# The first half of each output projection's first block, issued inside the last steps of the attention

**Trace summary.** How to read it: one execution, slowest core, us unless ns; L and a number is a source line. 1 busy time by engine, 2 the same in 40 slices (tenths; PEclk the granted TensorE clock), 3 DMA queues, 4 the chain that set the end, 5 groups by cost and what they waited for, 6 DMA issues and landing times.

```text
span 1262.2 us, 16174 instructions
## 1 busy us (share of the span) xinstructions
PE 1229.8 (97%) x5838; PEld 1020.2 (81%) x5838; DVE 944.0 (75%) x1060; ACT 841.1 (67%) x853; POOL 235.0 (19%) x118
## 2 busy tenths in 40 slices
PE   6999999999999997999999999999999999999996
PEld 5888888888888886888888888888888888888885
DVE  5697553333454556999889889889889989889896
ACT  5537554444367655777777777777777777777775
POOL 5572255555434210200000000000000000000010
PEclk9999999999999988999999999999999999999998
DMA  7443469655434209899999999999999999999990
GB/s 273 159 167 118 155 246 305 212 200 184 165 120 167 103 1 379 307 424 422 404 382 365 400 394 344 408 389 349 415 383 350 408 385 376 382 374 358 409 366 36
DMA packets 55245, 371.80 MB, mean 295 GB/s; under 512 B 6512, under 2 KB 6784, under 8 KB 12800
## 3 DMA queue, kind: packets, MB, share of 16 engines
q1 hardware_dynamic: 51968, 359.21, 74.5%
q0 software_dynamic: 3168, 11.54, 2.2%
q10 hardware_dynamic: 32, 0.02, 0.0%
HBM read 355.52 MB, written 15.20 MB: 294 GB/s over the span
## 4 chain that ended last, share of the span: by engine, by line
PE 93%; ACT 3%; DVE 2%; issue 1%; DMA 0%; POOL 0%; SPq 0%; ACTq 0%; DVEq 0%
PE ps L1465 28%; PE ps L1467 28%; PE ps L1466 28%; PE ps L1608 2%; PE ps L1780 2%; ACT w_hi L535 1%; PE ps L1618 1%; PE ps L1571 1%; PE ps L1488 1%; PE ps L1754 0%; PE ps L1632 0%; PE ps L1631 0%; ACT x_hi L568 0%; PE ps L1630 0%; PE ps L1670 0%
## 5 line engine op out<-in xcount | busy, mean ns | idle before, releaser
L1167 DVE TENSOR_TENSOR w_lo<-raw,w_hi 128x2048 fp32r<-128x2048 f32 x261 | 594.9, 2291 | 70.2 <-ACT w_hi L766 69.8
L766 ACT ACTIVATE w_hi<-raw 128x2048 fp32r<-128x2048 f32 x261 | 499.0, 1919 | 74.2 <-PE ps L1467 73.9
L1465 PE MATMUL ps<-w_hi,x_hi 128*128 128x512 f32 x1152 | 459.0, 398 | 4.0 <-POOL w_lo L1361 2.3
L1467 PE MATMUL ps<-w_hi,x_lo 128*128 128x512 f32 x1152 | 451.5, 392 | 0.0
L1466 PE MATMUL ps<-w_lo,x_hi 128*128 128x512 f32 x1152 | 450.7, 391 | 0.0
L1465 PEld LDWEIGHTS ps<-w_hi,x_hi 128*128 128x128 f32 x1152 | 217.9, 189 | 47.7 <-issue 3.1
L1467 PEld LDWEIGHTS ps<-w_hi,x_lo 128*128 128x128 f32 x1152 | 217.5, 189 | 46.7
L1466 PEld LDWEIGHTS ps<-w_lo,x_hi 128*128 128x128 f32 x1152 | 218.2, 189 | 43.4
L1361 POOL TENSOR_TENSOR w_lo<-raw,w_hi 128x640 fp32r<-128x640 f32 (+2 forms) x70 | 176.8, 2529 | 254.2 <-ACT w_hi L535 254.1
L879 DVE TENSOR_TENSOR w_lo<-raw,w_hi 128x1408 fp32r<-128x1408 f32 (+3 forms) x73 | 134.0, 1843 | 108.7 <-ACT w_hi L535 108.7
L535 ACT ACTIVATE w_hi<-raw 128x2048 fp32r<-128x2048 f32 (+2 forms) x73 | 133.9, 1851 | 62.3 <-PE ps L1467 39.6
(11 more groups left out here) (205 smaller groups left out, 757.6 us busy)
## 6 DMA issues: line engine op xcount, KB each, us to landing
raw<-moe_stream SPq DMA_DIRECT2D x264, 1024.0 KB, 7.5
raw<-pre_stream SPq DMA_DIRECT2D x67, 1024.0 KB, 4.9
xs<-y_sb SPq DMA_DIRECT2D x16, 512.0 KB, 8.6
xhat<-xs POOLq DMA_DIRECT2D x7, 512.0 KB, 13.0
ys<-y_sb POOLq DMA_DIRECT2D x7, 512.0 KB, 8.7
h<-x SPq DMA_DIRECT2D x1, 1024.0 KB, 4.8
out<-xhat SPq DMA_DIRECT2D x4, 256.0 KB, 3.3
cst<-consts SPq DMA_DIRECT2D x1, 600.0 KB, 9.0
```

Source lines behind the costliest of these rows:

```text
L766: nc.scalar.activation(w_hi[:, (PRE + m) % SPLIT, :], raw_at(s, UNIT), ACT.Copy).then_inc(hi_made, 1)
L1167: nc.vector.tensor_tensor(w_lo[:, i, :], raw_at(s, UNIT), w_hi[:, i, :].bitcast(F32), ALU.subtract).then_inc(lo_made_dve, 1)
L1465: pe.matmul(dst, xh, wh, start=first, stop=False)
L1467: return pe.matmul(dst, xl, wh, start=False, stop=last)
```

**Old kernel.**

- time, median of 3 runs: 1262.31 us (1260.92 to 1262.86)
- the profiled execution: its own time, its span: 1264.02 us, 1262.2 us
- granted TensorE clock, mean: 0.989
- busy: TensorE, VectorE, ScalarE, GpSimd: 97%, 75%, 67%, 19%
- the chain of work that ended last: TensorE 93%, ScalarE 3%, VectorE 2%, issue 1%

**Task.**

```python
h = h + mixer_a(rms_norm(h, a_norm[i]), a_w_in[i], a_w_out[i], cos, sin)
...
h = h + mixer_b(rms_norm(h, b_norm[j]), b_w_q[j], b_w_out[j], k_sh, v_sh, f_sh)
...
# both mixers end in
return o @ w_out        # 256 x 1024 by 1024 x 1024
```

**Change tried.** The body of the loop over one token tile becomes a function, `project_tile`. For the two blocks 8 and 17, unit 0 is left out of `project`; its tile 0 is issued in attention step 17, behind the turning of the last head's probabilities, and its tile 1 in step 18, behind the last head's value product, with the count of `used`.

```diff
+            def project_tile(b, i, t, wh, wl, s=None):
+
+                for k in range(KC // 2):
+                    c = i * KC // 2 + k
+                    if s is not None and t == 0:
+                        pe.wait_ge(spread_lo, KC * s + c + 1)
+                    cols = slice(k * HALF, (k + 1) * HALF)
+                    toks = slice(t * P, (t + 1) * P)
+                    mm = mm3(ps[:, bank_of(b, t), 0:HALF], x_hi[:, c, toks], x_lo[:, c, toks],
+                             wh[:, cols], wl[:, cols], c == 0, c == KC - 1)
+                return mm
...
                 for i, u in enumerate(us):
+                    if b in (B_OUT_A[0], B_OUT_B[0]) and i == 0:
+
+                        continue
                     wh, wl = split_of(u)
                     for t in range(T):
...
+                        mm = project_tile(b, i, t, wh, wl, s)
...
             def attention(k):
+                out_block = (B_OUT_A, B_OUT_B)[k][0]
...
                         mm.then_inc(probs_turned, 1)
+                        if m == HEADS - 1:
+
+                            wh, wl = split_of(units_of(out_block)[0])
+                            project_tile(out_block, 0, 0, wh, wl, (SPREAD_A, SPREAD_B)[k])
                     m = n - PV_LAG
...
                                   start=False, stop=True).then_inc(pv_done, 1)
+                        if m == HEADS - 1:
+                            project_tile(out_block, 0, 1, wh, wl).then_inc(used, 1)
                     if spread_round(n) is not None:
                         spread((SPREAD_A, SPREAD_B)[k], [spread_round(n)])
```

More of the change, by code:

```diff
@@ L1535, in project @@
                 us = units_of(b)
-                chunks = KC // len(us)
                 for i, u in enumerate(us):
+                    if b in (B_OUT_A[0], B_OUT_B[0]) and i == 0:
+                        continue
                     wh, wl = split_of(u)
                     for t in range(T):
[L1540 to L1547, removed]
+                        mm = project_tile(b, i, t, wh, wl, s)
                         if i == len(us) - 1 and t == 0:
```

**Outcome.** The edit saved 0.6% of the run time.

| | before | after |
|---|---|---|
| time, median of 4 runs | 1262.09 us (1260.92 to 1262.86) | 1254.56 us (1253.28 to 1255.31) |
| the profiled execution: its own time, its span | 1264.02 us, 1262.2 us | 1254.33 us, 1252.5 us |
| granted TensorE clock, mean | 0.989 | 0.993 |
| TensorE busy | 97% | 98% |

The kernel became faster: 0.994 of the time before, 95% interval 0.9929 to 0.9952, or 7.5 us.

A forecast was written before the change was run, and what follows sets the result against it. TensorE, busy for 97% of the span, was taken as the bound. Gains of 3.8 us in A and 5.0 us in B make 8.8, less about 4 if the clock falls; forecast 1254.5 us, range 1251.5 to 1259.

The forecast's parts named there:

- two waits: End of attention A: last value product waits for ScalarE's copy until 134.49, last transposition of head outputs until 135.97.
- 3.8 us for layer A: End of attention A: last transposition at 139.5, where before the first unit ended at 143.3; 3.8 us gained.
- 5.0 us for layer B: End of attention B: second unit starts at 461.2 instead of 466.2, 5.0 us gained, with the clock at full.
- the clock to stay at full: Both attention ends: dense matmuls stand where TensorE idled before its clock fell, so the clock is kept at full.
- the two terms' 8.8: Gains at the ends of attentions A and B, 3.8 and 5.0 us; half-clock time eats about 4 if the clock falls.
- the two cases: Clock kept at full, 8.8 us gained; or clock falls all the same and half-clock time eats about 4 us of it.
- everything behind to move up: Behind the projections: evictions, normalisation, routing and the weight ring's reload hang on the projections' ends and move up with them.
- the last head comes out later: End of attention: the last head comes out some 1.5 us later.
- The split of the next weight unit: Behind the last head: a weight split comes later with that head, which is some 1.5 us later.
- The last chunk of x: Ahead of the projection's second unit: later with the last head, ready about 1 us before the unit wants it.
- Its way to slower: Held-back value products delay splits and loads, TensorE runs dry in the second unit, clock falls: 1265 us; slower 0.03.

**Why the prediction was right.**

It said 1254.5 us, in 1251.5 to 1259; 1254.56 us was measured. The main cause of the gain: the output projection's first 24 matmuls now fill the time in which TensorE stood waiting at the end of each attention, and because they fill it, TensorE's clock no longer falls ahead of the projection. "The tail" below is the stretch from the last transposition of probabilities in an attention until the projection behind it has done 72 matmuls. By the traces it went from 22.48 to 18.67 us in layer A and from 23.95 to 18.67 us in layer B. Six useless matmuls per layer, put into the same holes of the kernel before, with nothing moved, brought it from 1261.8 to 1258.2 us; their trace shows the held-up operations at the same times as before and the clock at full. So about half of the 7.5 us is clock (3.6 us by the times; 1.56 us in A and 2.84 us in B by the traces) and the rest is waits filled (3.7 us by the times; 2.25 and 2.44 us by the traces). The traces' shares add up to more than the times give, and one execution of each kernel does not settle a difference of about 1 us.

Point by point:

- The prediction took two waits at the kernel's longest chain for the holes to fill: 1.07 us ahead of the last head's product with the values, which waits for ScalarE's copy behind a weight split of 1.91 us, and 0.59 us ahead of the transposition of the last head's output. Borne out: both are gone in the trace of after. With both halves of the unit issued behind the last head's value product, so that the first wait is open again, the kernel took 1257.8 us.
- It summed up 3.8 us for layer A: the traces give 3.81. The first twelve matmuls were put at 132.2 to 134.9 and ran from 131.20 to 134.04, in a trace that runs 0.9 us earlier; the projection's second unit was to start at 139.5 and started at 138.45, again with that 0.9.
- It summed up 5.0 us for layer B: the two traces give 5.28, but other executions give less, and this is the term that was mis-sized. The profile before has an execution in which the clock stayed at half for some 6.8 us in B; it took 1264.02 us, longer than every timed execution of that kernel (1260.67 to 1262.86). In the kernel with the change in layer A alone, whose layer B was as before, the clock stayed at half for some 3.4 us, and the tail was 1.25 us shorter, 4.03 us above the 18.67 of after. That kernel took 1258.0 us, 3.8 us less than before; the whole change took it to 1254.6, which leaves 3.4 to 3.7 us for B. One profile was taken for the usual length of the half-clock stretch.
- It expected the clock to stay at full, as dense matmuls stand where TensorE idled: borne out, 1.00 in every window of both tails. It also said that about 4 us of the two terms' 8.8 would be lost if the clock fell all the same, and its number, 7.8 us below the 1262.3 us of before, lies between the two cases. The measured 7.5 us came about in another way, with the clock kept and B's term too large. That the number was met to 0.1 us is luck.
- It expected everything behind to move up: from layer B's tail to the end of the run it is 785.0 us before and 785.3 after, and 298.96 and 298.93 between the tails. As predicted, the last head comes out later, by 1.3 us from the last transposition of probabilities (3.78 us before, 5.09 after). The split of the next weight unit, which was put down as later with it, starts 2.9 us later (5.13 and 8.07 us). The last chunk of x was to be ready about 1 us before it is wanted: VectorE is done with it at 139.58, and the second unit's matmuls on that chunk start at 140.60. None of this shows as a wait of TensorE; a cost of less than 1 us behind the tails is not excluded, since that last stretch took 784.1 to 785.3 us in six traces of different kernels with the same code there.
- Its way to slower, TensorE running dry in the second unit, did not come. The second unit's first matmuls follow every 0.23 us.

The Trainium skill, in "TensorE: Matmul & The Clock Gate", Part 1 (The HAM clock gate), says of the matmuls at the lower clock at a kernel's start that their number is run-variable for one and the same kernel. Here the same is seen in the middle of a kernel: of the matmuls at the start of layer B's projection, whose code was unchanged, twelve took 0.63 us or more in the kernel before and seven in the kernel with the change in layer A alone, where those at full clock took 0.39.

Not settled by the times: the place of the second twelve matmuls. With the first twelve alone moved the kernel took 1255.1 us, inside the scatter of 1254.6; only the traces set them apart, by 0.86 us a layer.

**What to carry to other kernels.**

At a seam between a latency-bound and a dense stage, look for dense work whose operands have long been ready, and issue it where the first stage waits, the earliest hole first: here the first twelve matmuls brought most of the gain (with them alone the kernel took 1255.1 us, with all 24 1254.6). A wait there cost twice in this kernel, once itself and once as half-clock time in the dense stage behind it; six throwaway matmuls in each layer's holes showed how much of it was clock. Take the length of a half-clock stretch from several executions, not from one profile.

**What the runs showed of the hardware that was not expected.**

- The clock fell without any long idle time. In layer A before the change TensorE was busy for 2.42 and then 1.92 of 3 us, with no idle stretch above 1.07 us, and it fell; six extra matmuls a layer kept it at 1.00. With the unit's first twelve matmuls alone moved, at 2.28 and 2.29 of 3 us, it stayed up in both layers. With all 24 behind the last head's value product, at 2.47 in A and 2.11 in B, it stayed in the one and fell in the other. Each is one execution, and the windows are cut at fixed times.
- The clock also differs at the kernel's very start, where all the kernels have the same code. The windows of the kernels before and after, 10 to 20 us from the start:

```profile
10.00:20.00 10.00, 6.59 (x33) 5.65 (x34) 6.67 (x10) 8.93 (x14) 4.83 (x3) 0.83 0.93 352
```

```profile
10.00:20.00 10.00, 8.87 (x43) 7.72 (x42) 6.66 (x12) 8.92 (x15) 4.20 (x3) 1.00 0.85 334
```

Three of the six profiled executions have 0.83 to 0.87 there and three 1.00, and the latter reach attention A's end 0.9 to 1.4 us earlier (130.48 to 130.94 against 131.83 to 131.88). That is the 0.9 us ahead of the tails by which the two profiled spans differ more than the medians do, beside the longer half-clock stretch in B. The three at 1.00 are those of the three kernels with the first twelve matmuls moved ahead in attention A, the other three those without; with one execution of each, whether that is chance stays open. The two tails account for the measured gain without it (3.81 us in A and, with the shorter half-clock stretch, 4.03 in B, against 7.5).
